# Moving 32 modulation units from the third layer's attention into the fourth's, with a one-bank, later-values attention order

## The diff under test

Bank 0 of layer 4's modulation stays in layer 3's attention; banks 1 and 2 (32 units) are put into layer 4's attention. The number of units per fill becomes one in each of the six fills of a head in layer 3, and 1, 1, 1, 2 in the four of layer 4. In layer 4 the second transposing bank becomes the units' accumulator: all transposes take the one that is left, and the rotations of queries and keys use the free half of the values' bank, as in layer 3. A new order for layer 4, `attend_late`, puts the values of an item off by one item: after the scores of item j come the values and the output of item j-2, and then the transposes of item j-1. The key block of the next head goes one fill earlier.

```diff
-UNITS_IN = (1, 2, 2, 2, 2, 2)
+UNITS_IN = {2: (1, 1, 1, 1, 1, 1), 3: (1, 1, 1, 2)}
...
-        if q.layer == 2:
+        if q.layer >= 2:
             s.pt, s.pt_free = "pv", last.get(("pv", 0))
             last["pv", 0] = signal("turn_read")
...
-            pt, free = take("pt", 2 if item.first or item.layer == 3 else 1, ev)
+            pt, free = take("pt", 2 if item.first else 1, ev)
...
+    def attend_late(items, fills):
+
+        nonlocal before, older
+        n = 2 * len(items)
+        for j, item in enumerate(items):
+            part = lambda k: [g for a in fills[k * len(fills) // n:(k + 1) * len(fills) // n] for g in [a()]]
+            scores(item)
+            if older:
+                values(older)
+                outputs(older)
+            step("E", item=item)
+            if before:
+                turn_probs(before)
+            part(2 * j)
+            normalize(item)
+            part(2 * j + 1)
+            older, before = before, item
...
     def attend_last():
-        nonlocal before
+        nonlocal before, older
+        if older:
+            values(older)
+            outputs(older)
         turn_probs(before)
         values(before)
         outputs(before)
-        before = None
+        before, older = None, None
...
-        s.pt, s.pt_free = take("pt", 1 if made.layer == 2 else 2, s.ev)
+        s.pt, s.pt_free = take("pt", 2 if made.layer < 2 else 1, s.ev)
...
-                groups = [[q_block], [k_block, q_norm, q_done], [mark, total, k_norm, k_made, v_block, k_done, scale],
+                groups = [[q_block, k_block], [q_norm, q_done], [mark, total, k_norm, k_made, v_block, scale, k_done],
                           [v_turn, turn_back, low]]
...
-                for _ in range(UNITS_IN[j] if ada_left else 0):
+                for _ in range(UNITS_IN[layer][j] if ada_left else 0):
...
-            attend(its, [lambda g=g: [f() for f in g] for g in groups])
+            fills = [lambda g=g: [f() for f in g] for g in groups]
+            if both:
+                attend(its, fills)
+            else:
+                attend_late(its, fills)
             last["kT", h % 2] = after("scores_done")
-            last["v", h % 2] = ("pv_done", c.get("pv_done", 0) + 1)
+            last["v", h % 2] = ("pv_done", c.get("pv_done", 0) + (1 if both else 2))
...
-    seam = layer_second(2, seam, ada_list(2, [1, 2]) + ada_list(3))
+    seam = layer_second(2, seam, ada_list(2, [1, 2]) + ada_list(3, [0]))
     seam = ffn(2, NT, [], seam)
-    seam = layer_second(3, seam)
+    seam = layer_second(3, seam, ada_list(3, [1, 2]))
```

## The program it belongs to

```python
mx = (silu_c @ w_ada[i] + b_ada[i])[:, None, :]          # six modulation vectors; the same for the context
sx1, ax1, gx1, sx2, ax2, gx2 = split(mx, 6)
hx = rmsnorm(x, norm1_g[i]) * (1 + ax1) + sx1            # the same for the context
conv, q, k, v, gates = split(hx @ w_in[i])               # 8 heads, two maps of 64 for each, values of 128
s = q . keys / 8                                         # keys: 256 tokens + 256 of the context
w = softmax(s[0]) - lam * softmax(s[1])
attn = rmsnorm(w @ vals, attn_norm_g[i]) * (1 - lam_init)
x = x + gx1 * merge(conformer_conv(conv), attn, gates) @ w_out[i]
x = x + gx2 * square(relu((rmsnorm(x) * (1 + ax2) + sx2) @ w_mlp1[i])) @ w_mlp2[i]
# the last layer computes only keys and values for the context
```

## Where the time went without the edit

| what | value |
|---|---|
| time, median of 3 runs | 2404.56 us (2403.45 to 2412.96) |
| profiled execution | 2403.49 us, span 2401.7 us |
| TensorE (PE) busy | 2317.8 us, 97% of the span |
| VectorE (DVE) busy | 1304.9 us, 54% |
| ScalarE (ACT) busy | 1069.0 us, 45% |
| chain of waits that ended last, share on PE | 85% |
| TensorE's records of modulation units at bank pt (line 1311) | 640 for 80 units, from 1027.1 to 1315.0 us |

### One profiled run, no edit

The page is one execution under the profiler, slowest core; times in us unless marked ns, Lnnn a source line. Parts: engine busy times, 40 slices in busy tenths (PEclk is TensorE's granted clock), DMA queues, the critical chain, the costliest instruction groups (busy, mean ns, idle before and its releaser), DMA issues.

```text
span 2401.7 us, 37234 instructions
## 1 busy us (share of the span) xinstructions
PE 2317.8 (97%) x14852; PEld 1925.9 (80%) x14852; DVE 1304.9 (54%) x2278; ACT 1069.0 (45%) x2046; POOL 33.6 (1%) x40
## 2 busy tenths in 40 slices
PE   6999999999989999999999999999999999999999
PEld 3657877777858899867667788888888887799999
DVE  4444533333655456567876434534434778756655
ACT  3443522222645345545556423622323765655443
POOL 0300000000010000000000000000000000000000
PEclk8999999999999999999999999999999999999999
DMA  7464333333244764345554322222222222154554
GB/s 283 158 248 148 106 114 114 123 123 105 104 152 133 255 218 162 128 171 190 193 202 158 123 97 88 80 97 97 97 96 97 88 88 72 61 166 142 193 180 145
DMA packets 94891, 336.05 MB, mean 140 GB/s; under 512 B 10624, under 2 KB 12672, under 8 KB 94464
## 3 DMA queue, kind: packets, MB, share of 16 engines
q1 hardware_dynamic: 94720, 333.67, 40.7%
HBM read 332.58 MB, written 1.05 MB: 139 GB/s over the span
## 4 chain that ended last, share of the span: by engine, by line
PE 85%; DVE 6%; ACT 5%; DMA 2%; issue 2%; SPq 0%; ACTq 0%; DVEq 0%
PE out L1358 23%; PE out L1359 22%; PE out L1360 22%; DMA raw<-stream 2%; PE sc L1431 2%; DVE w_lo L1763 2%; PE pt L1440 1%; PE pv L1458 1%; ACT w_hi L1497 1%; PE out L1311 1%; PE pt L1311 1%; PE pv L1456 1%; PE sc L1311 1%; ACT e_t L1656 1%; DVE stage L2080 1%
## 5 line engine op out<-in xcount | busy, mean ns | idle before, releaser
L1358 PE MATMUL out<-act_hi,w_lo 128*128 128x512 f32 (+1 forms) x2144 | 743.3, 347 | 13.7 <-DVE act_lo L1942 5.0
L1359 PE MATMUL out<-act_lo,w_hi 128*128 128x512 f32 (+1 forms) x2144 | 729.4, 340 | 0.0
L1360 PE MATMUL out<-act_hi,w_hi 128*128 128x512 f32 (+1 forms) x2144 | 729.2, 340 | 0.0
L1497 ACT CAST w_hi<-raw 128x1024 fp32r<-128x1024 f32 (+2 forms) x444 | 452.5, 1022 | 449.5 <-PE out L1360 416.3
L1763 DVE TENSOR_TENSOR w_lo<-raw,w_hi 128x1024 fp32r<-128x1024 f32 (+2 forms) x444 | 529.1, 1195 | 130.5 <-ACT w_hi L1497 130.4
L1358 PEld LDWEIGHTS out<-act_hi,w_lo 128*128 128x128 f32 x2144 | 408.5, 191 | 73.9 <-issue 19.0
L1360 PEld LDWEIGHTS out<-act_hi,w_hi 128*128 128x128 f32 x2144 | 408.1, 190 | 45.2
L1359 PEld LDWEIGHTS out<-act_lo,w_hi 128*128 128x128 f32 x2144 | 408.7, 191 | 43.1
L1358 PE MATMUL out<-mix_hi,w_lo 128*128 128x256 f32 (+1 forms) x1186 | 390.5, 329 | 3.9 <-DVE mix_lo L1785 2.1
L1359 PE MATMUL out<-mix_lo,w_hi 128*128 128x256 f32 (+1 forms) x1186 | 388.0, 327 | 0.0
L1360 PE MATMUL out<-mix_hi,w_hi 128*128 128x256 f32 (+1 forms) x1186 | 387.9, 327 | 0.0
(11 more groups left out here) (246 smaller groups left out, 2314.6 us busy)
## 6 DMA issues: line engine op xcount, KB each, us to landing
raw<-stream SPq DMA_DIRECT2D x604, 512.0 KB, 3.5
raw<-stream SPq DMA_DIRECT2D x16, 384.0 KB, 3.1
raw<-stream SPq DMA_DIRECT2D x16, 256.0 KB, 2.7
x<-xin SPq DMA_DIRECT2D x1, 2048.0 KB, 11.4
consts<-const SPq DMA_DIRECT2D x1, 1344.0 KB, 8.7
x<-ctx SPq DMA_DIRECT2D x1, 1024.0 KB, 5.8
out<-x SPq DMA_DIRECT2D x8, 128.0 KB, 1.7
consts<-const SPq DMA_DIRECT2D x1, 320.0 KB, 11.1
```

The source lines that it names most:

```text
L1358: nc.tensor.matmul(ps, wl, xh, start=(k == 0), stop=False)
L1359: nc.tensor.matmul(ps, wh, xl, start=False, stop=False)
L1360: ins = nc.tensor.matmul(ps, wh, xh, start=False, stop=(k == s.nk - 1))
L1497: nc.scalar.copy(w_hi[:, number % HL, 0:n], raw[:, place[number] % RAW, 0:n]).then_inc(S["hi_ready"], 1)
```

## A guess before measuring

The prediction took TensorE, busy 97% of the span, to bound both stages; moved work summed to zero, and filled waits gave about 1 + 3 + 0.5, or 4 us less, from 2404.5 to 2400.5 us, range 2392 to 2408 us.

## On the chip

Change in run time: +0.19%.

The changed kernel takes 2410.69 us (median of 12 runs, 2408.33 to 2412.96); before, 2404.68 us (12 runs beside them). The ratio is 1.0019, 95% interval 1.0011 to 1.0027: slower by about 4.6 us, where 4 us less were forecast, and outside the forecast range of 2392 to 2408 us.

What follows compares the result with a forecast made beforehand.

Steps and rivals of the forecast that it cites:

- The moved work was taken as a zero sum: Layers 3 and 4 attention: 32 units at 0.49 us each, 15.7 us lost in layer 3 and gained in layer 4.
- The waits in layer 3: Layer 3's attention: most of 2.0 us of transfer waits goes, waits for normalized probabilities grow 1 us; about 1 us gained.
- The order in layer 4: Layer 4's attention: the older item's values fill four waits for probabilities, 2.8 us, perhaps the 0.7 us one; counted as 3.
- The two waits of 2.6 us that were to stay: Layer 4's last head: waits for the convolution's normalization, expected to stay because no unit is left to fill them.
- the one for copied probabilities at the end: End of layer 4's attention: the last wait, 1.3 us, is partly covered by the older item's values, say 0.5 us.
- The rival that the prediction named: Layer 4: values wait for VectorE's read of rotated queries, about 1 us per eight heads; with layer 3's waits, about 2408 us.

## Afterwards

### Why the prediction was wrong

The kernel became 4.6 us slower (ratio 1.0019; by the medians 2404.68 to 2410.69 us). The main cause that the runs show is the price of a modulation unit, which depends on what stands beside it: the 32 units took 14.3 us less in layer 3 and 17.1 us more in layer 4. With the order held, their move made the two attentions 2.4 us longer; the rest is open, as said below. Three steps of the prediction are to be judged, and its rival.

**The moved work was taken as a zero sum.** The prediction took 0.49 us for each unit, half of a pair, on both sides: 15.7 us off in layer 3, 15.7 us on in layer 4. This step failed. The change took away the second unit of a pair in most fills of layer 3 and left the first, and a second unit costs only 0.44 us: units took 14.3 us less there (40.24 to 25.98 us). In layer 4 most units stand alone, at 0.54 us: 17.1 us more. That is 2.8 us on the wrong side in the units' own time alone.

The matmuls beside them change too, but not all in one direction. In layer 4's head periods the sums of squares that now follow a unit take 3.3 us instead of 2.5, while the transposes of the values that follow one take 3.2 us instead of 4.1 in the kernel with the new order and no units there. The runs bear out the price from both ends. With the changed kernel's units put in groups of two and three, at the same number in each head, it took 2408.15 us, 2.5 us less. With the kernel before left as it was, except that 21 of its pairs were split, it took 2411.93 against 2404.74 us. There, a unit that stands between other matmuls cost 0.29 us more than one that follows another unit, spread over it and its two neighbours. That price does not hold everywhere: the changed kernel has 29 more groups of units than the one before, and the move cost 2.4 us.

A unit uses only 2 columns of the array for each of four row ranges of its output bank, while its neighbours use 64 or 128 columns. The Trainium skill, TensorEngine Tiling (Array Packing), Key Properties, says that changing the tiling mode drains TensorE. The 0.29 us would fit that; that a drain is the reason is not shown by a run here.

**The waits in layer 3.** The prediction had the waits for transfers (2.0 us) go for the most part and the waits for probabilities grow by about 1 us. Both held: the first went altogether, the second grew from 3.7 to 5.1 us.

**The order in layer 4.** The prediction had the older item's values fill the four waits for probabilities, 2.8 us, and counted that, as 3 us, as gain. The waits went, but most of the gain did not stay, so this step failed too. With the new order and the single transposing bank alone and the units back in layer 3, layer 4's seven head periods took 0.8 us less (174.37 to 173.59 us), and the kernel 2406.74 us, ratio 1.0005 (0.9996 to 1.0014). The values had stood between the spreading of the keys' norm and the transposes of a finished head's output, and without them TensorE waited there, 2.4 us in six heads, until VectorE had formed the keys. It waited 2.0 us more in the last head, where the values had been standing between two steps of the convolution's norm. The two waits of 2.6 us that were to stay fell to 2.2 and 2.1 us, and the one for copied probabilities at the end from 1.3 to 0.9 us, close to the 0.5 us forecast. In the changed kernel the units fill the wait for the keys (0.3 us is left), but that is then no gain for the order. Units in layer 4 also brought 1.2 us of waiting for transfers, which the prediction did not have. Putting the last head's values back changed nothing (2410.53 us), since the wait only moved from one link of the chain to the one before it (2.0 to 0.8 us, 2.2 to 3.1 us). And the terms of the forecast gain add up to 4.5 us, where 4 us were taken.

**The rival that the prediction named**, values that wait in each head until VectorE has read the rotated queries from the shared bank, did not come about, although the measured time lies on its side: no row of waits in layer 4 has it, and the shared bank was in the kernel with the order alone too.

What stays open is the rest of the 4.6 us, of which the interval of the ratio reaches from 2.6 to 6.5 us. The mean granted clock of a run times its span counts a stretch at the lower clock for half. It gives 2381.0 us on average for the kernel before (35 runs), 2380.8 us for the one with the order alone (11 runs) and 2383.3 us for the changed one (12 runs): 2.3 to 2.5 us for the change, as in the traces. The two variants that measured like the changed kernel would make it 3 to 4 us (2384.7 us with one more unit in layer 3's first head, 2384.3 us with the last head's values put back). What is left, 1 to 2.5 us, would lie in how often the clock is lowered in the waits at the layers' seams. One place may belong to the new order and not to the units. From the last head's rotation in layer 4 to the end, all five traced kernels with the new order have the lower clock for 10.2 us in all, and take 332.6 to 334.2 us. Of three traces with the old order one has as much of it (332.2 us), and two have it for 3.4 us (329.6 and 329.5 us). But the kernel with the order alone is one of the five and was not slower beyond its interval, so the runs do not settle it. Nor was it tried to move the units without the new order.

### What to carry to other kernels

When small matmuls of another shape are used as filler, count how many times TensorE changes to them and back, not only how many there are: here a filler that joined another one was cheaper (0.44 us) than one that stood alone (0.54 us), which could also slow its neighbours. Take the price of moved work from a row of the arrangement it will have, on both sides of the move. And when a producer is put off to fill a wait, look at everything that hangs on it further down, for the wait may only move there.

### What the hardware showed that was not expected

A unit of four matmuls with 2 columns each took 0.54 us alone, 0.98 us in a pair and 1.41 us in a group of three. Split out of a pair, it made the transposes before it 0.09 us and the sums behind it 0.09 us longer. The granted clock at the start of layer 3 was 1.00 in one execution of a program and 0.69 for 5 us in another, behind the same wait of 2.8 us for probabilities, and 0.50 for 5 us in a kernel whose work up to there is the same.
